# A top-2 mixture of experts in a two-layer encoder: the experts' turns pipelined over their border, rows fetched by an indexed DMA instead of a one-hot product, and TensorE's loop over the chunks of a turn written out

## The edit

1. **Rows.** `gather` goes, but for the first turn (`gather_first`). The tokens are written once to memory (`xs_d`). In each turn TensorE multiplies the one-hot matrix of the next turn by a column of token numbers (`tok_i`) right after chunk 6 (`number_rows`), ACT copies the numbers to `got_i`, GpSimd issues an indirect DMA that fetches 128 rows of 4 KB into `got` (`fetch`), and TensorE transposes `got` ahead of the last `gate_up` with eight transposes (`turn_rows`).
2. **Border.** The last `down` of a turn now stands behind the first `gate_up` of the next. `y_hi` and `y_lo` move into chunk 0 of the next turn (`put_high`, `put_low`), `xh` and `xl` into chunk 10 (`next_high`, `next_low`), the scatter behind the `gate_up` of chunk 1 (`put_rows`), and the one-hot matrices from chunk 6 to chunk 5. The last turn also does a first `gate_up` of a turn that doesn't follow.
3. **Loop.** TensorE's inner loop over chunks is a Python loop: the chunks stand one behind the other in the code.

```diff
-        def swiglu_pe(pe, turn, after_first, before_last):
+        def swiglu_pe(pe, turn, put_rows, number_rows, turn_rows, turn_weights, rows_ready):
             n = turn * NCH
-            gate_up(pe, n)
-            after_first()
             turn_h(pe, n)
             gate_up(pe, n + 1)
+            put_rows()
             down(pe, n, True, False)
             turn_h(pe, n + 1)
-            with pe.Fori(2, NCH) as c:
-                gate_up(pe, c + n)
-                down(pe, c + (n - 1), False, False)
-                turn_h(pe, c + n)
-            before_last()
+            for lo, hi in ((2, MID), (MID, NCH - 1)):
+                for c in range(lo, hi):
+                    gate_up(pe, n + c)
+                    down(pe, n + (c - 1), False, False)
+                    turn_h(pe, n + c)
+                if hi == MID:
+                    number_rows()
+            turn_rows()
+            gate_up(pe, n + (NCH - 1))
+            turn_weights()
+            down(pe, n + (NCH - 2), False, False)
+            turn_h(pe, n + (NCH - 1))
+            rows_ready()
+            gate_up(pe, n + NCH)
             down(pe, n + (NCH - 1), False, True)
...
                     if part == 0:
                         act.wait_ge(s["gu_used"], 2 * (n + c) + 2)
                         act.wait_ge(s["h_ok"], n + c)
                         act.activation(sg[:, 0, :], ps[:, 4, 0:FC], ACT.Silu).then_inc(s["silu_ok"], 1)
+                        if c == NCH - 1:
+                            next_high()
+                    elif part == 1:
+                        if c == 0:
+                            put_high()
                     elif part == 2:
                         act.wait_ge(s["tr_ps"], n + (c + 1))
                         act.copy(hTh[:].rearrange("z t n -> z (t n)"), ps[:, 6, 0:FC]).then_inc(s["hT_hi"], 1)
+                        if c == MID - 1:
+                            act.wait_ge(s["idx_ps"], turn)
+                            act.wait_ge(s["got_in"], turn * 16 - 16)
+                            act.copy(got_i[:], ps[:, 3, 0:1]).then_inc(s["got_ok"], 1)
...
+            def fetch(turn):
+
+                pool.wait_ge(s["got_ok"], turn)
+                pool.indirect_dma_start(got, None, xs_d, bass.IndirectOffsetOnAxis(got_i[:], 0)
+                                        ).then_inc(s["got_in"], 16)
+
+            pool.wait_ge(s["xs_out"], 16)
+            for turn in range(1, 1 + NE):
+                fetch(turn)
...
+                def turn_rows():
+                    pe.wait_ge(s["got_in"], turn * 16)
+                    for b, k0 in ((5, 0), (7, KT // 2)):
+                        for k in range(k0, k0 + KT // 2):
+                            mm = pe.transpose(ps[:, b, (k - k0) * P:(k - k0 + 1) * P], got[:, k * P:(k + 1) * P], ident[:])
+                        mm.then_inc(s["gath_ps"], 1)
+
+                def number_rows():
+                    pe.wait_ge(s["acc_ok"], 4 * turn + 4)
+                    pe.wait_ge(s["hot_ok"], turn + 1)
+                    for m in range(MT):
+                        mm = pe.matmul(ps[:, 3, 0:1], pg[:, m, :], tok_i[:, m:m + 1], start=m == 0, stop=m == MT - 1)
+                    mm.then_inc(s["idx_ps"], 1)
...
             pe.wait_ge(s["route_ok"], 1)
-            gather(1)
+            gather_first()
+            pe.wait_ge(s["xe_lo"], 2)
+            gate_up(pe, NCH)
```

More of the change, by code:

```diff
@@ L41 @@
 TURNS = 1 + NE + NOV
+MID = 7
 ALPHA = (2.0 * 2) ** 0.25
@@ L577, in _ @@
             pstep(pool.tensor_scalar(posx[:, :, 1 + NE:TURNS], posx[:, :, 1 + NE:TURNS], -float(P), None, ALU.add))
-            pool.tensor_copy(over_i[:], nf[:, 0:2 + NOV]).then_inc(s["over_ok"], 1)
+            pstep(pool.tensor_copy(over_i[:], nf[:, 0:2 + NOV]))
+            pool.sem_inc(s["over_ok"], 1)
+            def fetch(turn):
[5 more added lines that the diff above has]
+                fetch(turn)
+            n_over = pool.value_load(over_i[0:1, 0:1], min_val=0, max_val=NOV)
+            for i in range(NOV):
+                with pool.If(n_over > i):
+                    fetch(i + (1 + NE))
         def products(pe, o, lhs, rhs, start, stop):
@@ L670, in swiglu_dve @@
                         dve.tensor_tensor(h[:, 0, :], sg[:, 0, :], ps[:, 4, FC:2 * FC], ALU.mult).then_inc(s["h_ok"], 1)
+                        if c == NCH - 1:
+                            next_low()
+                    elif part == 1:
+                        if c == 0:
+                            put_low()
                     elif part == 2:
@@ L968, in _, with gather_first @@
             pe.matmul(ps[:, 7, 2 * NE:3 * NE], ones[:], sel[:, 1], start=False, stop=True).then_inc(s["rank_ps"], 1)
-            def gather(turn):
-                pe.wait_ge(s["hot_ok"], turn)
+            def gather_first():
+                pe.wait_ge(s["hot_ok"], 1)
                 for b, k0 in ((5, 0), (7, KT // 2)):
@@ L993, in expert_pe, with turn_weights @@
             def expert_pe(turn):
-                pe.wait_ge(s["xe_lo"], 2 * turn)
-                def before_last():
-                    pe.wait_ge(s["acc_ok"], 4 * turn + 4)
+                def turn_weights():
                     for m in range(MT):
@@ L1004, in before_last @@
                     mm.then_inc(s["scat_ps"], 1)
-                    gather(turn + 1)
-                swiglu_pe(pe, turn, lambda: scatter(turn), before_last)
+                def turn_rows():
[10 more added lines that the diff above has]
+                    mm.then_inc(s["idx_ps"], 1)
+                swiglu_pe(pe, turn, lambda: scatter(turn), number_rows, turn_rows, turn_weights,
+                          lambda: pe.wait_ge(s["xe_lo"], 2 * turn + 2))
             pe.wait_ge(s["route_ok"], 1)
-            gather(1)
+            gather_first()
+            pe.wait_ge(s["xe_lo"], 2)
+            gate_up(pe, NCH)
             with pe.Fori(1, 1 + NE) as turn:
@@ L1207, in xe_high, with put_high @@
                              bank(b)).then_inc(s["xe_hi"], 1)
+            def put_high(turn):
+                act.wait_ge(s["w_ok"], turn)
+                act.wait_ge(s["down_ok"], turn * NCH)
+                act.activation(y_hi[:], ps[:, 0:2, :], ACT.Copy, scale=w_slot[:]).then_inc(s["y_hi_ok"], 1)
             def expert_act(turn):
-                swiglu_act(act, turn, lambda i: uses(turn, i))
+                swiglu_act(act, turn, lambda i: uses(turn, i), lambda: put_high(turn), lambda: xe_high(turn + 1))
                 act.wait_ge(s["scat_ps"], turn)
@@ L1213, in expert_act @@
                 act.copy(w_slot[:], ps[:, 2, MT * P:MT * P + 1]).then_inc(s["w_ok"], 1)
-                xe_high(turn + 1)
-                act.wait_ge(s["w_ok"], turn)
-                act.wait_ge(s["down_ok"], (turn + 1) * NCH)
-                act.activation(y_hi[:], ps[:, 0:2, :], ACT.Copy, scale=w_slot[:]).then_inc(s["y_hi_ok"], 1)
             act.preload_act_table(ACT.Silu)
@@ L1229, in _ @@
                     expert_act(i + (1 + NE))
+            put_high(n_over + (1 + NE))
             norm_sqrt(3)
@@ L1685, in add_outputs, with put_low @@
                                   res[:, m, b * 512:(b + 1) * 512], ADD).then_inc(s["acc_ok"], 1)
+            def put_low(turn):
+                dve.wait_ge(s["w_ok"], turn)
+                dve.wait_ge(s["y_hi_ok"], turn)
+                dve.scalar_tensor_tensor(y_lo[:, 0:2], ps[:, 0:2, :], w_slot[:], y_hi[:].bitcast(F32), MUL, SUB_
+                                         ).then_inc(s["y_lo_ok"], 1)
             def expert_dve(turn):
@@ L1784, in layouts @@
     o["iota8"] = c(np.tile(np.arange(NE, dtype=np.float32), (P, 1)))
+    o["tok_i"] = c(np.arange(SEQ, dtype=np.float32).reshape(MT, P).T)
     o["iotaP"] = c(np.tile(np.arange(P, dtype=np.float32), (P, 1)))
```

30 lines of the change are left out of this document (15 added, 15 removed).

## What the kernel has to compute

```python
def swiglu(x, w_gate, w_up, w_down):
    return (jax.nn.silu(x @ w_gate) * (x @ w_up)) @ w_down

def moe_swiglu(x, router_w, w_gate, w_up, w_down):   # t: 256 x 1024, width of an expert 2816
    logits = t @ router_w                            # 256 x 8
    top_val, top_idx = lax.top_k(logits, 2)
    top_w = jax.nn.softmax(top_val, axis=-1)
    combine = einsum('tk,tke->te', top_w, one_hot(top_idx, 8))
    for e in range(8):
        out += combine[:, e:e+1] * swiglu(t, w_gate[e], w_up[e], w_down[e])
```

## The kernel as it stood

| what | value |
|---|---|
| median of 3 runs | 1393.77 us (1392.55 to 1395.01) |
| profiled execution, its own time | 1391.6 us |
| its span in the profile | 1389.7 us |
| PE busy | 1238.3 us, 89% of the span |
| DVE busy | 1124.7 us, 81% |
| ACT busy | 752.6 us, 54% |
| GpSimd (POOL) busy | 130.9 us, 9% |
| bytes moved by DMA | 406.64 MB |

### One profiled run, no edit

One profiled execution on the slowest core, in us unless ns is written; L12 is line 12 of the kernel. 1 busy time (PEld: TensorE's weight loads), 2 busy tenths in 40 slices (PEclk: granted clock), 3 DMA queues, 4 the chain that ended last, 5 costly groups with the idle time before them and its releaser, 6 DMA issues.

```text
span 1389.7 us, 18765 instructions
## 1 busy us (share of the span) xinstructions
PE 1238.3 (89%) x6818; PEld 991.3 (71%) x6818; DVE 1124.7 (81%) x1158; ACT 752.6 (54%) x735; POOL 130.9 (9%) x151
## 2 busy tenths in 40 slices
PE   6938699999658595999999999999999999999994
PEld 3533477778548485788888888888888888888883
DVE  7374898998646946699899898897997997997996
ACT  1151233333212533577677676776776776776772
POOL 0122620000050002720000000000000000000000
PEclk9979899999865697999999999999999999999997
DMA  9455588999796765399799799799798897997950
GB/s 323 91 227 91 178 305 308 296 334 307 211 390 258 308 228 178 114 375 368 303 374 369 289 376 370 301 376 368 290 375 333 339 372 287 377 369 299 377 236 31
DMA packets 73501, 406.64 MB, mean 293 GB/s; under 512 B 8816, under 2 KB 23920, under 8 KB 27888
## 3 DMA queue, kind: packets, MB, share of 16 engines
q1 hardware_dynamic: 67824, 376.69, 69.9%
q0 software_dynamic: 5632, 29.37, 7.6%
HBM read 382.43 MB, written 23.59 MB: 292 GB/s over the span
## 4 chain that ended last, share of the span: by engine, by line
PE 67%; DVE 17%; issue 5%; DMA 5%; ACT 4%; SPq 1%; DVEq 0%; ACTq 0%
PE ps L585 19%; PE ps L587 19%; PE ps L586 19%; DVE mem L1237 6%; PE ps L727 4%; DVE ffn_wl L1466 2%; ACT wh L636 2%; DMA mem<-in_ffn_w 2%; PE ps L604 1%; DVE res L1244 1%; DMA mem<-in_s_bt 1%; PE ps L789 1%; DVE sg L1237 1%; DMA mem<-in_w_in 1%; SPq L385 1%
## 5 line engine op out<-in xcount | busy, mean ns | idle before, releaser
L658 DVE TENSOR_TENSOR wl<-mem,wh 128x2048 fp32r<-128x2048 f32 x266 | 609.4, 2294 | 73.5 <-ACT wh L636 72.3
L636 ACT CAST wh<-mem 128x2048 fp32r<-128x2048 f32 x266 | 507.6, 1912 | 127.7 <-PE ps L587 127.6
L585 PE MATMUL ps<-wh,xl 128*128 128x512 f32 x704 | 281.5, 400 | 3.0 <-DVE xl L1473 1.6
L587 PE MATMUL ps<-wh,xh 128*128 128x512 f32 x704 | 275.2, 391 | 0.0
L586 PE MATMUL ps<-wl,xh 128*128 128x512 f32 x704 | 274.7, 390 | 0.0
L585 PEld LDWEIGHTS ps<-wh,xl 128*128 128x128 f32 x704 | 132.2, 188 | 29.9 <-issue 4.8
L587 PEld LDWEIGHTS ps<-wh,xh 128*128 128x128 f32 x704 | 132.2, 188 | 28.3
L586 PEld LDWEIGHTS ps<-wl,xh 128*128 128x128 f32 x704 | 132.5, 188 | 25.2
L585 PE MATMUL ps<-wh,hTl 128*128 128x512 f32 x352 | 138.0, 392 | 2.0 <-DVE hTl L673 2.0
L587 PE MATMUL ps<-wh,hTh 128*128 128x512 f32 x352 | 137.5, 390 | 0.0
L586 PE MATMUL ps<-wl,hTh 128*128 128x512 f32 x352 | 137.2, 390 | 0.0
(11 more groups left out here) (245 smaller groups left out, 1538.3 us busy)
## 6 DMA issues: line engine op xcount, KB each, us to landing
mem<-in_moe_w SPq DMA_DIRECT2D x266, 1024.0 KB, 6.7
mem<-in_ffn_w SPq DMA_DIRECT2D x33, 1024.0 KB, 8.3
w_d<-mem SPq DMA_DIRECT2D x8, 1152.0 KB, 6.9
mem<-w_d SPq DMA_DIRECT2D x8, 1152.0 KB, 7.9
mem<-q_d POOLq DMA_DIRECT2D x8, 1024.0 KB, 17.1
mem<-in_s_bt POOLq DMA_DIRECT2D x8, 1024.0 KB, 10.0
w_d<-mem POOLq DMA_DIRECT2D x8, 1024.0 KB, 9.5
mem<-w_d SPq DMA_DIRECT2D x8, 1024.0 KB, 8.6
```

Source lines behind the costliest of these rows:

```text
L585: pe.matmul(o, ll, rh, start=start, stop=False)
L587: return pe.matmul(o, lh, rh, start=False, stop=stop)
L636: act.copy(wh[:, j, :], ring[:, slot, :]).then_inc(s["gu_hi" if j < 2 else "dn_hi"], 1)
L658: dve.tensor_tensor(wl[:, j, :], ring[:, slot, :], wh[:, j, :].bitcast(F32), ALU.subtract).then_inc(s["gu_lo" if j < 2 else "dn_lo"], 1)
```

## A guess before measuring

TensorE, busy 99.64 of 100.10 us a turn, was taken as the bound. Saving 2.87 us a turn, -23.0 over eight, plus +7.5 once gave -15.5: 1378 us by the median, own range 1375 to 1382, wider range 1374 to 1387.

## On the chip

Run time went down by 1.2%.

The changed kernel takes 1376.88 us (median of 4 runs, 1374.95 to 1377.38) where the kernel before, run on the same chip, takes 1393.16 (1392.43 to 1395.01): a ratio of 0.9879, 95% interval 0.9862 to 0.9896, 16.3 us less. 1378 was forecast. The profiled execution took 1377.38 us, its span is 1375.6. It ran a second time beside the last experiment: 1372.14 us (5 runs, 1370.55 to 1377.48), ratio 0.9852 (0.9829 to 0.9876).

A forecast was written before the change was run, and what follows sets the result against it.

The forecast's parts named there:

- numbers: After chunk 6, two one-column float32 products in `number_rows` add 0.36 us a turn on TensorE.
- wait for `h` behind the scatter: Behind a turn's first `gate_up` and scatter, TensorE idled 0.24 us for `h`; the moved last `down` covers it.
- Bound: TensorE bounds the turns, busy 99.64 of 100.10 us; DMA doesn't bound, since weights arrive ahead of use.
- Rows and border: Gather and `hTl` wait leave the path, -4.07 us a turn, another `gate_up` covering the chain; border wait goes, -0.24.
- Transposes: Eight transposes of fetched rows ahead of the last `gate_up` cost 0.135 us each, +1.08 a turn.
- Loop: Writing out TensorE's loop over chunks changes nothing, as its sequencer runs ahead and hides register work: 0 us.
- Once: Unused last-turn `gate_up`, +5.44 us, plus first-turn wait behind the first `gate_up`, +2.10 less what was counted: +7.5 together.
- ACT and DVE: At the border every wait is met, four by 0.03 to 0.18 us; rival, late there: +8 us, chance 0.15.
- the walk: Step-by-step timing of ACT, DVE and TensorE at the border, from zero at chunk 10's `gate_up`, leaving out row overlaps.
- The DMA of rows: Fetch between chunks 6 and 9 has 22.9 us and stays hidden; rival, late rows: 1390 and far up, chance 0.07.
- Code: Rival: the longer turn's code doesn't stay with TensorE, each jump back waits, 8 x 1.75 = 14 us; chance 0.08.
- Tail: After the turns, the wait for `y_lo` covers TensorE's longer way past the unused second loop: adds nothing.

The follow-up runs named there:

- the last experiment: Changed kernel plus nine unread filler products behind turn 1's first `gate_up`, and this turn's one-hot matrix written in chunk 7 instead of 5: 1373.61 us, ratio 0.9862.
- e3: Kernel before with the DMA of rows alone, eight transposes standing where the gather stood, border and loops kept: 1406.64 us, ratio 1.0082.
- the halves: Kernel before with the border and written-out loop but no DMA of rows (1392.85 us, 0.9987), and with the DMA of rows alone (1406.64 us, 1.0082).
- e1: Kernel before with only TensorE's chunks 2 to 10 of a turn written out: 1390.34 us, ratio 0.9967.
- e5: Changed kernel with TensorE's inner loop kept, as two loops around the numbers: 1375.18 us, ratio 0.9876.
- e7: Changed kernel with the token numbers after chunk 8 instead of 6, gather issued two chunks later: 1412.80 us, ratio 1.0142.
- e6: Changed kernel with the token numbers after chunk 7 instead of 6, gather issued one chunk later: 1376.07 us, ratio 0.9890.

## Review

### Why the prediction was right, and where its terms were not

The mechanism was right and the time near, partly because errors cancelled. For the stretch, -15.5 us were forecast and -18.8 measured. One step failed, the loop, and one cost was missing, the clock behind the wait in turn 1. The pieces:

| term | forecast | measured |
|---|---|---|
| gather and its wait, a turn | -4.07 | gone, no wait at `down` (762.23) |
| eight transposes | +1.08 | +0.87 (0.79 and 0.08 of the step ahead) |
| numbers | +0.36 | +0.38 |
| wait for `h` behind the scatter | -0.24 | gone |
| loop | 0 | -0.36 (late chunk's step 0.63 to 0.27) |
| a turn | -2.87 | -3.54 (100.09 to 96.55) |
| eight turns | -23.0 | -28.3 |
| once | +7.5 | +9.5 (28.3 - 18.8) |

**Bound.** Right: TensorE had no room before and has none now, so what leaves its path counts, once nothing else waits in its place (e3).

**Rows and border.** Right, and the two are one mechanism. By the yardstick the halves give +0.2 (with the loop's -3.8 in it) and +12.2; together -18.8. Who adds up the halves forecasts a slower kernel. The prediction took the gather's 4.07 us out whole because `gate_up` covers the chain; e3 shows what they are worth without it: nothing, and then 1.6 us of clock in most turns.

**Transposes.** Mis-sized: 0.135 each was read from a pair, where the switch between kinds of product weighs on two; in a row of eight one takes 0.11. That is 0.2 a turn, 1.7 in all.

**Loop.** The step that failed: "I cost writing it out at nothing ... TensorE's sequencer runs ahead of the matmuls and hides its register work". This nearly holds at the jumps of the other chunks. In the late chunk `h` came only 0.06 us ahead of its transposes, and behind them stood 0.43 us that went with the loop (e1), of which the change wins 0.36; that it was register work and jump of a sequencer which had stopped at the wait is the likely reading. The prediction had the row, 0.63 with "<-issue" beside it, and read all of it as DVE's lateness. e1 (-3.8 over eight turns) and e5 (+2.3 to +2.5) show it from both sides. It had been foreseen that the late chunk moves and stays; its step shrank to 0.27, 0.14 over the others.

These terms make -3.42; 0.12 us a turn are left. The steps behind chunks 2 and 4, 0.17 and 0.21 in the kernel before and 0.14 after (0.13 in e1), are 0.1 of them.

**Once.** 5.44 for the unused `gate_up` stands. So does 2.10 for turn 1: from the start of its last `gate_up` matmul to `turn_h` it is 2.33 (576.34 to 578.67), less one step of 0.227. Not foreseen was the clock behind it (seven matmuls at 0.43 instead of 0.227): turn 1 took 98.26 us where the next took 96.55, 1.7 more. The three make 9.2; that leaves 0.3 unaccounted.

**ACT and DVE.** Right, and closer than it might look. From the last `gate_up` (756.10), in DVE's and ACT's timelines:

```profile
759.12 1.92 ACT L665 CAST wh<-mem 128x2048 fp32r<-128x2048 f32 x1 [1.59 <-PE ps L608]
761.07 2.29 DVE L696 TENSOR_TENSOR wl<-mem,wh 128x2048 fp32r<-128x2048 f32 x1 [1.14 <-ACT wh L665]
763.61 1.28 DVE L1529 TENSOR_TENSOR xl<-ps,xh 128x512 fp32r<-128x512 f32 x2
765.04 4.52 DVE L696 TENSOR_TENSOR wl<-mem,wh 128x2048 fp32r<-128x2048 f32 x2
769.48 0.42 DVE L716 TENSOR_TENSOR hTl<-ps,hTh 128x256 fp32r<-128x256 f32 x1
```

The splits start at 3.02 and 4.97 us (3.05 and 5.0 in the walk), `xl` ends at 8.79 (8.98) with TensorE there at 9.11 (9.01), `hTl` ends at 13.80 (14.28). The overlaps that the walk had left out came to 0.2 to 0.5 us and made the slacks 0.3 to 0.8 where it had 0.03 to 0.18.

**The DMA of rows.** Right: hidden. It landed in 9.9 to 11.1 us, below the bounds of 11.6 to 20.8 taken from `q_d`, and was issued 2.5 us after the end of chunk 6 (729.56 to 732.02; 2.4 said). Its GpSimd row takes 2.56 us and its landing is much the same in all turns, beside DVE's splits. GpSimd's small operations do wait for DVE, in the change as in the earlier trace rows, yet the rule of the Trainium skill (SBUF — State Buffer, "SBUF: two separate sides"), that a shared port can starve descriptors, made nothing late here. The estimate of 3.2 us by the Trainium skill (DMA: Bandwidth & Descriptors, "Anatomy of one DMA") lies below every landing: 5.9 us with no weights beside it (turn 8 of e7), 10.7 beside weights, where all DMA moved 364 GB/s. So the load beside it costs 4.8 of the 10.7; whether waiting for DVE has a part in the rest isn't shown. The sum is the same by either.

**Code.** Right: it stays. With about 126 rows to a page, the prediction's estimate, the 446 rows of a turn are three and a half pages, so four or five; q8 has 30 rows in the run where it had 27, and 30 in e1 too; TensorE's queue of code has no row in turns 2 to 8, and no gap without a releaser stands at the jump back. The rule of the Trainium skill (Runtime: NRT & Kernel Launch, "Instruction fetch mechanics"), a window of two pages beyond which a taken branch waits, is not what this trace shows for TensorE. The same section gives TensorE a code memory of 128 KiB, which is eight pages of 16 KiB, and by that figure, which the prediction left aside, the trace agrees. The measurement decides: more than two stay.

**Tail.** Right: from the last `down` matmul to the end of the span 22.73 us (1352.87 to 1375.6), before 22.6 (1367.08 to 1389.7).

**The total.** The profiled execution came near 1378 with a stretch 3.3 us shorter than forecast and a mixture that began 4.6 us late; that these cancel is luck. The second set of runs, at 1372.14, lies 2 us below the wider range of 1374 to 1387: the runs of one program differ by more than this sum's errors, and the range had been made for the sum alone.

### What to carry to other kernels

Before work is taken off a saturated engine, look at what waits behind it: if a chain of other engines runs beneath it, as here 4.87 us beneath a 3.8 us product, the work is cover, and it can go only when something else is put over the chain. Judge such halves by the stretch between two rows that bracket the change and not by the total, which here hid 2 us that the stretch shows to 0.3. And ask of each wait left over whether the engine's clock falls behind it, since a wait of 2 to 3 us then cost 1.6 to 1.7 us more, in most executions here and not in all.

### What the runs showed of the hardware

- **Clock after a wait.** Idle times of 1.94 us (turn 1), 2.99 us (e3) and 3.86 us (e7) on TensorE were followed by about 3 us at granted clock 0.50, with steps of 0.43 us. It isn't the length of the wait alone: the wait of turn 1 was followed by the lower clock in four executions and by 1.00, with steps of 0.227, in two (e6, e7); the wait of 3.0 us in e3 by the lower clock six times of eight. Behind the seven waits of e7, 3.78 to 4.40 us, it fell each time. What decides this was not found.
- **A loop's jump on TensorE** showed as 0.00 to 0.08 us in a chunk whose operand was there well ahead, and as 0.43 us where it came 0.06 us ahead (e1); in e5 the two steps there are 0.24 longer.
- **An indexed DMA** of 128 rows of 4 KB kept GpSimd 2.5 us and landed 10.7 us after its issue in the median, within 9.9 to 11.1 in every turn, with DMA busy for 92% of the turn; without weights beside it, it landed in 5.9 us (e7).
